# Memory attention: scores as two fp32r products, and its key tiles among the last tiles of the output projection

## The edit

The scores' operands are kept as fp32r parts. `QM` holds the high part of a head's queries in its 64 rows and the low part in the other 64; `KM` holds the high part of the keys in both halves, `KML` the low part in both. ScalarE makes the high parts, VectorE the low ones, and each unit's scores are two fp32r products in place of one float32 product. `QM` is no longer cleared. A unit waits only for the keys and queries of its own pair of heads. The first key tile, with the memory's norm in front of it, stands behind tile 5 of the output projection, and its head norm behind tile 6; the second key tile stands behind tile 7. The weights' order in HBM follows. `mk`'s normed columns move from `xb` to `tmpn`.

```diff
--- before.py
+++ after.py
@@ -58,8 +58,9 @@
     for v in range(3):
         c += [(("nv", v, half), 1056, True) for half in range(2)]
     c += [(("ks", k), 1024, True) for k in range(4)]
-    c += [(("wout2", k), 1024, True) for k in range(8)]
-    c += [(("mk", k), 1024, True) for k in range(2)] + [(("mq", k), 1024, True) for k in range(2)]
+    c += [(("wout2", k), 1024, True) for k in range(6)] + [(("mk", 0), 1024, True)]
+    c += [(("wout2", k), 1024, True) for k in (6, 7)] + [(("mk", 1), 1024, True)]
+    c += [(("mq", k), 1024, True) for k in range(2)]
     c += [(("mv", 0, half), 1024, True) for half in range(2)]
     c += [(("mo", half), 1024, True) for half in range(2)]
     return c + ffn("ffn2")
@@ -285,9 +286,10 @@
         hm = sb("hm", [128, KT, 256], at=mem)
         mh = sb("mh", [128, KT, 256], F32R, at=mem)
         ml = sb("ml", [128, KT, 256], F32R, at=mem)
-        KM = sb("KM", [128, 2, 256], at=mem)
+        KM = sb("KM", [128, 4, 256], F32R, at=mem)
+        KML = sb("KML", [128, 4, 256], F32R, at=mem)
         VM = sb("VM", [128, 2, 256], at=mem)
-        QM = sb("QM", [128, 4, T], at=mem)
+        QM = sb("QM", [128, 4, T], F32R, at=mem)
         Pb3 = sb("Pb3", [128, 4, L], at=mem)
         PT3 = [sb(f"PT3{i}", [128, 640], at=mem) for i in range(2)]
         xmh = sb("xmh", [128, KT, T], F32R, at=mem)
@@ -2118,9 +2120,7 @@
 
         def xb_read(on, key):
 
-            if key == ("mq", 1):
-                on.wait_ge(*v_out["mk", 1, "put"])
-            elif key in NORMED[2:]:
+            if key in NORMED[2:]:
                 was = NORMED[NORMED.index(key) - 2]
                 on.wait_ge(*roped[was + ("cos",)])
                 on.wait_ge(*rot[was])
@@ -2129,7 +2129,7 @@
 
             kind, c = key
             if kind == "mk":
-                return 256, xb[:, 0, 256 * c:256 * c + 256], scratch[:, 3, 256 * c:256 * c + 256]
+                return 256, tmpn[:, 0, 256 * c:256 * c + 256], scratch[:, 3, 256 * c:256 * c + 256]
             if kind == "mq":
                 return T, xb[:, 1 - c, 0:T], scratch[:, c, 0:T]
             return T, xb[:, NORMED.index(key) % 2, 0:T], scratch[:, 3, 0:T]
@@ -2745,17 +2745,19 @@
 
         def memory_pe(e, on):
             for c in residual_pe(e, on, ("wout2",), mix_ao, T, M, lambda key: pair(key, SINGLES)):
+                if c == 5:
+                    norm_pe(e, on, "memkv", 256, 1, pair("memkv", SINGLES), [(3, acc["mem", 7])])
                 if c == 6:
-                    norm_pe(e, on, "memkv", 256, 1, pair("memkv", SINGLES), [(3, acc["mem", 7])])
-            for c in range(2):
-                claim(on, pair(("mk", c), SINGLES), 1, v_out["mk", c])
-                feature_tile(e, on, ("mk", c), out_of(("mk", c), 256), 256, 0, normed("memkv"), (mh, ml))
+                    head_norm_pe(e, on, ("mk", 0), SINGLES)
+                if c in (5, 7):
+                    key = ("mk", c // 7)
+                    claim(on, pair(key, SINGLES), 1, v_out[key])
+                    feature_tile(e, on, key, out_of(key, 256), 256, 0, normed("memkv"), (mh, ml))
             norm_pe(e, on, "memx", T, 1, pair("memx", SINGLES), SUMMED("memx"))
             for c in range(2):
                 claim(on, pair(("mq", c), SINGLES), 1, v_out["mq", c])
                 feature_tile(e, on, ("mq", c), out_of(("mq", c), T), T, 0, normed("memx"), (xmh, xml))
                 if c == 0:
-                    head_norm_pe(e, on, ("mk", 0), SINGLES)
                     head_norm_pe(e, on, ("mk", 1), SINGLES)
                 else:
                     head_norm_pe(e, on, ("mq", 0), SINGLES)
@@ -2789,6 +2791,31 @@
                 claim(on, pair(("mo", m), SINGLES), 1, v_out["mo", m])
                 mo_cols(m, 0, T, 3).then_inc(*(rows("mo", m) if m % 4 < 3 else tile("mo", m // 4)))
 
+        def memory_high_act(e, on, key):
+
+            kind, c = key
+            on.wait_ge(*x_norm[key])
+            for j, (p0, p1) in enumerate(((0, 64), (64, 128))):
+                to, src = (QM if kind == "mq" else KM)[:, 2 * c + j, :], head_cols(key)[1][p0:p1]
+                r = e.activation(to[p0:p1], src, ACT.Copy)
+                if kind == "mk":
+                    r = e.activation(to[64 - p0:128 - p0], src, ACT.Copy)
+                r.then_inc(*a_out(*key, "high", j))
+
+        def memory_low_dve(e, on, key):
+            kind, c = key
+            for j, (p0, p1) in enumerate(((0, 64), (64, 128))):
+                on.wait_ge(*x_norm[key])
+                on.wait_ge(*a_out[key + ("high", j)])
+                if kind == "mq":
+                    high, lows = QM[p0:p1, 2 * c + j, :], [QM[64 - p0:128 - p0, 2 * c + j, :]]
+                else:
+                    low = KML[:, 2 * c + j, :]
+                    high, lows = KM[p0:p1, 2 * c + j, :], [low[p0:p1], low[64 - p0:128 - p0]]
+                for dst in lows:
+                    r = e.tensor_tensor(dst, head_cols(key)[1][p0:p1], high.bitcast(F32), ALU.subtract)
+                r.then_inc(*v_lo(*key, j))
+
         def mo_done(m):
             return rows["mo", m] if m % 4 < 3 else tile["mo", m // 4]
 
@@ -2803,21 +2830,28 @@
                         on.wait_ge(*acc["mem", k - 1])
                     dst = scratch[:, 3, 256:512] if k else scratch[:, 3, 0:256]
                     e.activation(dst, hm[:, k, :], ACT.Square).then_inc(*sq("mem", k))
-                if c == 6:
+                if c == 5:
                     norm_act_scale(e, on, "memkv", 256, 1, bank["memkv"], 0, rstm[:, :])
-            for c in range(2):
-                split_hi(e, on, PART["mk", c] + 2)
-                head_square_act(e, on, ("mk", c), [sums["memkv", 0, 0]])
+                    split_hi(e, on, PART["mk", 0] + 2)
+                    head_square_act(e, on, ("mk", 0), [sums["memkv", 0, 0]])
+                elif c == 6:
+                    head_norm_act(e, on, ("mk", 0))
+                elif c == 7:
+                    memory_high_act(e, on, ("mk", 0))
+            split_hi(e, on, PART["mk", 1] + 2)
+            head_square_act(e, on, ("mk", 1), [sums["memkv", 0, 0]])
             norm_act_scale(e, on, "memx", T, 1, bank["memx"], 0, rst[:, 0:T])
             split_hi(e, on, PART["mq", 0] + 2)
             head_square_act(e, on, ("mq", 0), [sums["memx", 0, 0]])
-            head_norm_act(e, on, ("mk", 0))
             head_norm_act(e, on, ("mk", 1))
+            memory_high_act(e, on, ("mk", 1))
             split_hi(e, on, PART["mq", 1] + 2)
             head_norm_act(e, on, ("mq", 0))
             head_square_act(e, on, ("mq", 1), [sums["memx", 0, 0]])
+            memory_high_act(e, on, ("mq", 0))
             split_hi(e, on, PART["mv", 0, 0] + 2)
             head_norm_act(e, on, ("mq", 1))
+            memory_high_act(e, on, ("mq", 1))
             for i in range(2):
                 on.wait_ge(*token_done("mv", 0, i, 2))
                 on.wait_ge(*v_one["rt", "memkv"])
@@ -2834,8 +2868,6 @@
             split_hi(e, on, PART["mo", 1] + 2)
 
         def memory_dve(e, on):
-            on.wait_ge(*pv["sb", 7])
-            e.memset(QM[:, :, :], 0.0).then_inc(*v_one("qm"))
             for c in range(KT):
                 key = ("wout2", c)
                 on.wait_ge(*tile[key])
@@ -2851,26 +2883,24 @@
                             on.wait_ge(*acc["mem", k - 1])
                         e.tensor_tensor(scratch[:, 3, 0:256], scratch[:, 3, 0:256], scratch[:, 3, 256:512],
                                         ALU.add).then_inc(*acc("mem", k))
-            on.wait_ge(*a_one["memkv", "scale"])
-            head_out_dve(e, on, ("mk", 0), rstm[:, :])
+                if c == 5:
+                    on.wait_ge(*a_one["memkv", "scale"])
+                    head_out_dve(e, on, ("mk", 0), rstm[:, :])
+                elif c == 6:
+                    head_norm_dve(e, on, ("mk", 0))
+                elif c == 7:
+                    memory_low_dve(e, on, ("mk", 0))
             head_out_dve(e, on, ("mk", 1), rstm[:, :])
             on.wait_ge(*a_one["memx", "scale"])
             head_out_dve(e, on, ("mq", 0), rst[:, 0:T])
-            for c in range(2):
-                head_norm_dve(e, on, ("mk", c))
-                on.wait_ge(*x_norm["mk", c])
-                e.tensor_copy(KM[:, c, :], head_cols(("mk", c))[1]).then_inc(*v_out("mk", c, "put"))
+            head_norm_dve(e, on, ("mk", 1))
+            memory_low_dve(e, on, ("mk", 1))
             head_out_dve(e, on, ("mq", 1), rst[:, 0:T])
             for c in range(2):
                 head_norm_dve(e, on, ("mq", c))
                 if c == 0:
                     turned_scale_dve(e, on, "memkv", 2, rTm)
-                on.wait_ge(*x_norm["mq", c])
-                on.wait_ge(*v_one["qm"])
-                src = head_cols(("mq", c))[1]
-                for j in range(2):
-                    r = e.tensor_copy(QM[64 * j:64 * j + 64, 2 * c + j, :], src[64 * j:64 * j + 64, :])
-                r.then_inc(*v_out("mq", c, "put"))
```

(16 more changed lines are left out.)

## What the kernel has to compute

```python
x = x + nsa_and_stick_breaking(...) @ w_out            # (512 x 1024) @ (1024 x 1024)
x = x + memory_cross_attention(rms_norm(x, mem_x_norm), rms_norm(mem, mem_kv_norm), wq, wk, wv, wo, g_q, g_k)

def memory_cross_attention(h, mem_n, wq, wk, wv, wo, g_q, g_k):
    q = rms_norm((h @ wq).reshape(B, T, MEM_HEADS, HEAD_DIM), g_q)
    k = rms_norm((mem_n @ wk).reshape(B, M, MEM_HEADS, HEAD_DIM), g_k)
    v = (mem_n @ wv).reshape(B, M, MEM_HEADS, HEAD_DIM)
    s = jnp.einsum('bqhd,bkhd->bhqk', q, k).astype(jnp.float32) * HEAD_DIM ** -0.5
    p = jax.nn.softmax(s, axis=-1)
    o = jnp.einsum('bhqk,bkhd->bqhd', p, v).astype(h.dtype).reshape(B, T, MEM_HEADS * HEAD_DIM)
    return o @ wo
```

## Where the time went without the edit

| | |
|---|---|
| runs, us | 1860.59, 1871.54, 1861.98 (median 1861.98) |
| profiled execution, us | 1859.73 (span 1857.9) |
| TensorE busy | 1829.4 us, 98% of the span |
| VectorE, ScalarE, GpSimd busy | 62%, 41%, 25% |
| granted TensorE clock | 1.00 |
| TensorE's share of the chain that ended last | 91% |

### One profiled run, no edit

How to read it: one execution, slowest core, us unless ns; L and a number is a source line. 1 busy time by engine, 2 the same in 40 slices (tenths; PEclk the granted TensorE clock), 3 DMA queues, 4 the chain that set the end, 5 groups by cost and what they waited for, 6 DMA issues and landing times.

```text
span 1857.9 us, 29611 instructions
## 1 busy us (share of the span) xinstructions
PE 1829.4 (98%) x12020; PEld 1631.3 (88%) x12020; DVE 1151.1 (62%) x1677; ACT 769.7 (41%) x1392; POOL 465.7 (25%) x322
## 2 busy tenths in 40 slices
PE   9999999999999999999999999999999999999999
PEld 8999888979988887999988877989767879999887
DVE  7542465555416657899984555646556579999531
ACT  4122455321235644444433324446565544444331
POOL 5433211354341123000034423320003420000343
PEclk9999999999999999999999999999999999999999
DMA  4222100223220012332323233200003213323232
GB/s 166 97 84 89 38 4 21 78 87 98 81 97 7 24 35 93 120 126 94 103 75 102 91 112 123 82 24 1 1 1 114 91 59 122 126 92 103 72 98 102
DMA packets 41048, 145.49 MB, mean 78 GB/s; under 512 B 5072, under 2 KB 5328, under 8 KB 40784
## 3 DMA queue, kind: packets, MB, share of 16 engines
q1 hardware_dynamic: 40912, 143.59, 22.9%
HBM read 140.40 MB, written 2.10 MB: 77 GB/s over the span
## 4 chain that ended last, share of the span: by engine, by line
PE 91%; DVE 5%; ACT 2%; issue 1%; DMA 1%; POOL 0%; SPq 0%; DVEq 0%; ACTq 0%
PE ps L470 23%; PE ps L471 23%; PE ps L472 23%; PE ps L1066 6%; PE ps L1097 5%; PE ps L1082 2%; PE ps L2668 1%; PE ps L2651 1%; DVE xl L560 1%; PE ps L2409 1%; PE ps L2639 1%; PE ps L1276 1%; DVE nm L1143 0%; PE ps L2654 0%; DVE scratch L613 0%
## 5 line engine op out<-in xcount | busy, mean ns | idle before, releaser
L454 POOL TENSOR_TENSOR wl<-raw,wh 128x1024 fp32r<-128x1024 f32 (+1 forms) x170 | 411.1, 2418 | 1021.8 <-ACT wh L446 1021.7
L446 ACT ACTIVATE wh<-raw 128x1024 fp32r<-128x1024 f32 (+1 forms) x178 | 188.9, 1061 | 607.1 <-PE ps L472 541.9
L470 PE MATMUL ps<-xh,wh 128*128 128x264 f32 (+3 forms) x1144 | 384.3, 336 | 6.2 <-ACT wh L446 2.5
L471 PE MATMUL ps<-xl,wh 128*128 128x264 f32 (+3 forms) x1144 | 380.8, 333 | 0.0
L472 PE MATMUL ps<-xh,wl 128*128 128x264 f32 (+3 forms) x1144 | 380.4, 332 | 0.0
L472 PE MATMUL ps<-XSh,wl 128*128 128x256 f32 (+1 forms) x864 | 283.4, 328 | 0.0
L470 PE MATMUL ps<-XSh,wh 128*128 128x256 f32 (+1 forms) x864 | 283.1, 328 | 0.3 <-DVE wl L1749 0.3
L471 PE MATMUL ps<-XSl,wh 128*128 128x256 f32 (+1 forms) x864 | 283.1, 328 | 0.0
L470 PEld LDWEIGHTS ps<-xh,wh 128*128 128x128 f32 x1144 | 215.2, 188 | 33.8 <-issue 7.8
L471 PEld LDWEIGHTS ps<-xl,wh 128*128 128x128 f32 x1144 | 215.3, 188 | 22.5 <-issue 1.0
L472 PEld LDWEIGHTS ps<-xh,wl 128*128 128x128 f32 x1144 | 215.4, 188 | 22.0
(11 more groups left out here) (419 smaller groups left out, 3472.6 us busy)
## 6 DMA issues: line engine op xcount, KB each, us to landing
raw<-wstream SPq DMA_DIRECT2D x176, 512.0 KB, 3.3
rawx<-wpairs SPq DMA_DIRECT2D x44, 512.0 KB, 3.5
raw<-wpairs SPq DMA_DIRECT2D x24, 512.0 KB, 3.5
raw<-wstream SPq DMA_DIRECT2D x10, 528.0 KB, 3.3
h<-xT SPq DMA_DIRECT2D x4, 528.0 KB, 5.8
out<-h SPq DMA_DIRECT2D x8, 256.0 KB, 4.2
xs<-wpairs SPq DMA_DIRECT2D x2, 512.0 KB, 4.5
HF<-wpairs SPq DMA_DIRECT2D x2, 512.0 KB, 5.4
```

What stands on the lines that cost most here:

```text
L446: e.activation(wh[p % 2][:, 0:n], raw[c % 2][:, 0:n], ACT.Copy).then_inc(*w_hi(p))
L454: e.tensor_tensor(wl[p % 2][:, 0:n], raw[c % 2][:, 0:n], wh[p % 2][:, 0:n].bitcast(F32), ALU.subtract).then_inc(*w_lo(p))
L470: e.matmul(o, w_h, x_h, start=start, stop=False)
L471: e.matmul(o, w_h, x_l, start=False, stop=False)
```

## On the chip

About level: a run takes 0.26% more time than it did.

The kernel with the change took 1865.61 us (median of 20 runs), the kernel before 1860.60 us (median of 20 runs). The ratio is 1.0026, with a 95% interval of 1.0020 to 1.0032: slower by about 5 us.

The account below looks back on a forecast made before the run. The prediction took TensorE to bound the kernel from the output projection to the memory attention. Its terms, 1.4 - 0.9 + 2.0 + 0.4 - 2.2, gave +0.7 us; it forecast 1862.4 us, no change, range 1857.5 to 1867.0.

Parts of the forecast that it names:

- A stall of about 1.4 us in front of the memory's norm: Behind projection tile 5, TensorE would wait about 1.4 us for VectorE's sum of squares, which the sixth tile hid before.
- The 0.9 us wait for GpSimd between the key tiles goes: At the second key tile, the 0.89 us wait for GpSimd's low parts would vanish between long tiles: -0.9 us.
- A stall of about 2.0 us in front of the queries' norm: Behind the last projection tile, the squares need 4.9 us and one key tile covers 2.9 us: +2.0 us.
- +0.4 us at the start of the scores: The first units need only the first query pair, but wait for VectorE's last low parts and ScalarE's high parts: +0.4 us.
- -2.2 us for the cheaper scores: In the memory attention, 16 units each save 0.19 us of TensorE time, 3.0 us, of which 2.2 us was kept.
- The strongest way to slower: Both new stalls whole, attention at ScalarE's pace so cheaper scores give nothing, added VectorE work late in the softmax: about 1866 us.

## Review

### Why the time lay in the range and most of the loss was missed

The prediction was no change, 1862.4 us within 1857.5 to 1867.0; the kernel took 1865.61 us, about 5.0 us more than the 1860.60 us before, where the sum had come to +0.7. Against its starting point of 1861.98 us the sum gives 1862.7 and not 1862.4, and that starting point, a median of three, was 1.4 us too long. So the time lay in the range, but partly by luck: 4.3 us of the loss were not in the sum. The main cause is stalls of TensorE that the move and the scores' added work on ScalarE open, and the clock that falls behind two of them. In the traces the changed stretch is 5.8 us longer: 2.7 us by the later sums of the two norms less the wait that went (waits of 1.35 and 2.08 us against one of 0.89, and what starting again takes), 2.4 us by a later start of the attention, 3.0 us by the granted clock of 0.50, less 2.4 us that the cheaper scores give. The sizes of the last two come from runs: when the stalls were filled with idle products, the stretch was 3.0 us shorter and the attention's units took 15.47 us against 17.91 before.

- **A stall of about 1.4 us in front of the memory's norm.** Right: 1.35 us, released by VectorE's last addition for it, which ended 1.37 us behind the projection tile (1.39 before).
- **The 0.9 us wait for GpSimd between the key tiles goes.** Right: no such wait is left.
- **A stall of about 2.0 us in front of the queries' norm, with one key tile in place of two as cover.** Right in size, 2.08 us. It rested on the chain behind the last tile keeping its 4.9 us. With the key tiles moved and the old scores kept, that chain grew, since an addition of 0.68 us started just behind a GpSimd split and took 2.86 us; the stall was then 4.27 us. That the chain kept its length in the change was luck: the high parts that ScalarE makes for the scores held the split back.
- **+0.4 us at the start of the scores.** This step failed: the first transposes came 2.4 us later behind the values. I had let the first units go ahead on the first query pair, priced the added wait for ScalarE's high parts at 0.4 us, and put the other added copies into idle time. But ScalarE works in order: it made the first pair's high parts, 1.29 us, ahead of the second pair's norm, and the second pair's high parts ahead of the copies of the values, which held the PSUM bank (where TensorE writes) of the third score. The high parts also stood ahead of a weight's rounding, and so of GpSimd's split of it, and VectorE's multiplication for the second norm ended 0.55 us behind that split. With ScalarE reordered and VectorE's low parts put behind both head norms, the same work, 1.5 of the 2.4 us went; the other 0.9 us stay unexplained.
- **-2.2 us for the cheaper scores.** The price was right, the gain was not paid out: 1.0 us in the change, 2.4 us once the clock was kept at 1.00. The other 1.4 us were lost to the clock at the attention's start.
- **Not in the sum at all: the clock.** The sum took products at 0.23 and 0.12 us a start behind every stall, as in the trace of before, where the granted clock was 1.00. Behind the 2.08 us stall it was 0.50 for some 3 us, which cost 1.6 us: with 16 products that nobody reads put into that stall alone, the stretch from the norm's sum to the end of the values went from 22.25 to 20.66 us in the trace (the medians differ by 0.5 us). With all three stalls filled the kernel took 1863.24 us, 2.4 us less than the change.

The strongest way to slower that the prediction named, about 1866 us by stalls that come whole and scores that give nothing, came near the time and to half the reason: the stalls came whole, and the scores gave 1.0 of 2.4 us, but what they lost went to the clock and not to ScalarE's pace in the units.

Neither half of the change is the only cause: the move with the old scores took 1867.24 us, the new scores with the keys in their old place 1864.11 us.

### What to carry to other kernels

Where TensorE bounds a kernel and stands at the full clock, price a new stall twice: its own length, and what the products behind it lose if the clock falls (1.6 us here behind a stall of 2.08 us, 1.4 us behind two of 2.91 and 1.35 us close together). When work moves earlier, list what it was covering; when a step is added to an engine that works in order, read what stands behind it in that engine's program, not only the chain it belongs to. If a stall can't be removed, products that nobody reads can hold the clock: with three stalls filled its mean was 1.000 in 10 of 11 executions, and the kernel 2.4 us shorter.

### What the runs showed of the hardware that I had not expected

- Behind a stall of 2.08 us the granted clock fell from 1.00 to 0.50, in two traces of two (the change, and the change with ScalarE reordered); behind the stall of 1.35 us in front of the memory's norm it did not fall, and neither did it behind waits of 0.63, 0.24, 0.24 and 1.17 us in a row, with a few products between them. The length of a stall does not settle it: the reordered kernel has the 2.08 us stall in its trace, and two of its 11 executions had a mean clock of 1.000.
- A VectorE addition of two SBUF tiles (SBUF is the memory on the chip that the engines share) took 0.68 us with GpSimd idle and also when it started 0.02 us ahead of a GpSimd split of a weight, and 2.86 us when it started 0.03 us behind one. Taking the scores' work off ScalarE let GpSimd start 1.1 us earlier, and VectorE's chain was 2.2 us longer with it.
